# First block's gates moved from beside the last routing to the head of the dense stage, and every second row of the last stage added by VectorE

### What is the reference?

```python
def peer_ffn(h, w_q, sub_keys, u_tab, v_tab):          # blocks of 128 tokens
    def block(xb):
        q = (xb @ w_q).reshape(Tb, PEER_HEADS, 2, half)
        s = jnp.einsum('thpd,pkd->thpk', q, sub_keys)
        sv, si = lax.top_k(s, PEER_TOPK)                # 16 of 128 keys, two halves
        cand = sv[:, :, 0, :, None] + sv[:, :, 1, None, :]
        cv, ci = lax.top_k(cand.reshape(Tb, PEER_HEADS, PEER_TOPK * PEER_TOPK), PEER_TOPK)
        ...
        eidx = i1 * N_KEYS + i2                         # expert = first key * 128 + second key
        g = jax.nn.softmax(cv, axis=-1)
        u, v = u_tab[eidx], v_tab[eidx]
        a = jax.nn.gelu(jnp.einsum('thkd,td->thk', u, xb), approximate=False)
        return jnp.einsum('thk,thkd->td', g * a, v)
```

### Which lines change?

The first block's gates are scheduled from slot 770 to 800 and the second block's from slot 801 to 835, so both lie at the head of the dense stage; the dense product's phases follow from slot 836 instead of 812. `EARLY`, the number of `u` rows of step 3 that may use ten buffers instead of six, goes from 40 to 64. The transposed second keys lie in the used-up half of `g` instead of in `dots`, which the `u` sums of step 3 now write meanwhile. In the last stage VectorE adds the first 18 rows and every second of the others, 137 of 256 instead of 78.

```diff
--- before.py
+++ after.py
@@ -45,7 +45,7 @@
 ROWS, DIAG_RING = 12, 5
 
 BESIDE_HOTS, BESIDE_STREAM, STREAM = 10, 6, 3
-EARLY = 40
+EARLY = 64
 
 DIAG_LEAD, POOL_LAG = 2, 4
 
@@ -77,7 +77,7 @@
 def of_vector(m, r, slot):
 
     if m == STEPS - 1:
-        return r < ALONE or r % 4 == 3
+        return r < ALONE or r % 2 == 1
     n = slot // STAGE + 1
     lo, route, _ = beside(n)
     return r % 2 == 1 if lo <= slot < route else r % 16 == 15
@@ -287,7 +287,7 @@
 
     first = STAGE * DENSE_STEP
     out = []
-    for b, lo, hi in ((0, beside(DENSE_STEP + 1)[1] + 3, first + STAGE - 2), (1, first + STAGE + 2, first + STAGE + EARLY + 3)):
+    for b, lo, hi in ((0, first + STAGE + 2, first + STAGE + EARLY // 2), (1, first + STAGE + EARLY // 2 + 1, first + STAGE + EARLY + 3)):
         out += [(f"x{b}", lo), (f"xt{b}", lo), (f"xe{b}", lo)]
         for i in range(GROUPS_OF_FOUR + 2):
             at = lo + 1 + (hi - lo - 1) * i / (GROUPS_OF_FOUR + 2)
@@ -386,7 +386,7 @@
 
         gates = [arena[:, (1 - b) * KEYS * P:(2 - b) * KEYS * P].rearrange("p (i t) -> p i t", t=P) for b in range(2)]
         first_keyT, weightT = sb("first_keyT", [P, P]), arena[:, 2 * KEYS * P:2 * KEYS * P + P]
-        second_keyT = [dots[:, b] for b in range(2)]
+        second_keyT = [g[:, DENSE_STEP % 2, b * SLOTS:(b + 1) * SLOTS] for b in range(2)]
         hots = [rows[:, BESIDE_HOTS + i].rearrange("p (a t k) -> p a t k", a=2, t=FOUR) for i in range(2)]
         keys_int = rows[:, ROWS - 1, 0:2 * SLOTS].bitcast(u32).rearrange("p (a s) -> p a s", a=2)
         keys_of = rows[:, ROWS - 1, 2 * SLOTS:4 * SLOTS].rearrange("p (a s) -> p a s", a=2)
```

### Where does the old version spend its time?

One profiled execution on the slowest core, in us unless ns is written; L12 is line 12 of the kernel. 1 busy time (PEld: TensorE's weight loads), 2 busy tenths in 40 slices (PEclk: granted clock), 3 DMA queues, 4 the chain that ended last, 5 costly groups with the idle time before them and its releaser, 6 DMA issues.

```text
span 3503.0 us, 31738 instructions
## 1 busy us (share of the span) xinstructions
PE 2844.9 (81%) x9866; PEld 1750.9 (50%) x9866; DVE 2340.0 (67%) x5542; ACT 881.1 (25%) x2045; POOL 2086.7 (60%) x1803
## 2 busy tenths in 40 slices
PE   8887089999886688889887698886358999969898
PEld 7676066556442265546442286575345444424343
DVE  1328876885799576785889588779998566652222
ACT  2521123441111123332111124334365000001121
POOL 0000376776777776776777776562165566657776
PEclk9879599899999999889999997578656999989999
DMA  5112499999999999999999998785378999979998
GB/s 185 52 48 97 146 385 412 358 351 385 386 364 350 402 397 411 349 359 382 394 385 356 369 403 318 242 323 176 103 230 303 414 413 413 413 306 378 366 357 340
DMA packets 284359, 1122.65 MB, mean 320 GB/s; under 512 B 31521, under 2 KB 31649, under 8 KB 263201
## 3 DMA queue, kind: packets, MB, share of 16 engines
q0 software_dynamic: 258048, 939.64, 71.6%
q1 hardware_dynamic: 26144, 180.99, 13.1%
HBM read 1117.35 MB, written 3.15 MB: 320 GB/s over the span
## 4 chain that ended last, share of the span: by engine, by line
PE 43%; POOL 18%; DVE 11%; DMA 11%; issue 8%; ACT 2%; another core or an unknown queue 0%; ACTq 0%; DVEq 0%; POOLq 0%
POOL rows L1764 18%; PE acc L969 14%; DMA rows<-expert_v,idx 9%; PE bank L949 6%; PE acc L949 6%; PE bank L653 4%; PE bank L644 3%; DVE rows L1701 3%; DVE arena L1300 2%; DMA rows<-expert_u,idx 2%; PE bank L934 2%; PE bank L864 1%; PE bank L814 1%; DVE rows L1669 1%; PE bank L635 1%
## 5 line engine op out<-in xcount | busy, mean ns | idle before, releaser
L1764 POOL DMA_INDIRECT rows<-expert_u,idx x1024 | 1229.3, 1200 | 993.9 <-DVE dots L1701 386.7
L1701 DVE CUSTOM_DVE_ANT_0 rows<-rows,h 128x1024 f32<-128x1024 f32 x1024 | 1242.3, 1224 | 473.4 <-DMA rows<-expert_u,idx 430.4
L969 PE MATMUL acc<-rows,arena 128*128 128x512 f32 x2192 | 1070.8, 629 | 356.2 <-DMA rows<-expert_v,idx 294.7
L1764 POOL DMA_INDIRECT rows<-expert_v,idx x768 | 854.6, 1113 | 360.1 <-issue 205.2
L969 PEld LDWEIGHTS acc<-rows,arena 128*128 128x128 f32 x2192 | 410.0, 198 | 902.4 <-issue 836.7
L644 PE MATMUL bank<-arena 128*128 128x256 f32 x1792 | 420.1, 390 | 17.9 <-DVE arena L1300 16.8
L644 PEld LDWEIGHTS bank<-arena 128*128 128x128 f32 x1792 | 349.8, 197 | 95.2 <-issue 45.5
L1290 ACT ACTIVATE arena<-consts,wgt 128x128 f32<-128x128 f32 x548 | 208.4, 398 | 725.9 <-PE acc L969 437.6
L1720 DVE SCALAR_TENSOR_TENSOR later_X<-rows,wgt,later_X 128x1024 f32<-128x1024 f32 x149 | 191.3, 1284 | 289.3 <-DMA rows<-expert_v,idx 281.7
L653 PE MATMUL bank<-arena 128*128 128x256 f32 (+1 forms) x1280 | 281.5, 377 | 4.1 <-issue 2.9
L982 ACT ACTIVATE arena<-bank 128x256 f32<-128x256 f32 (+5 forms) x340 | 124.0, 383 | 602.9 <-PE bank L644 208.9
(11 more groups left out here) (203 smaller groups left out, 2555.8 us busy)
## 6 DMA issues: line engine op xcount, KB each, us to landing
arena<-weights SPq DMA_DIRECT2D x100, 1024.0 KB
rows<-expert_v SPq DMA_DIRECT2D x64, 1024.0 KB
rows<-expert_u,idx POOLq DMA_INDIRECT x1024
rows<-expert_v,idx POOLq DMA_INDIRECT x768
arena<-in_x SPq DMA_DIRECT2D x1, 1024.0 KB, 5.2
n2w_wide<-parameters SPq DMA_DIRECT2D x2, 512.0 KB
later_X<-in_x SPq DMA_DIRECT2D x1, 1024.0 KB, 7.8
out<-arena SPq DMA_DIRECT2D x1, 1024.0 KB
```

The costliest lines, as they stand in the source:

```text
L969: last = T.matmul(acc[:, at_h], diag[:, i % DIAG_RING], row[:, at_h], start=(at_t == by_tensor[0]), stop=(at_t == by_tensor[-1]))
L1701: made(V.tensor_tensor_reduce(out=row, in0=row, in1=h2[:], scale=1.0, scalar=0.0, op0=ALU.mult, op1=ALU.add, accum_out=dots[:, b % 2, at_s ...
L1764: pool.indirect_dma_start(out=rows[:, row, :], out_offset=None, in_=u_dram if kind == "u" else v_dram, in_offset=bass.IndirectOffsetOnAxis ...
```

### What were the times without the change?

| | |
|---|---|
| median of 3 runs | 3519.89 us (3517.72 to 3520.36) |
| profiled execution, its own time | 3504.9 us |
| its span in the trace | 3503.0 us |
| busy: TensorE, VectorE, GpSimd, ScalarE | 2844.9, 2340.0, 2086.7, 881.1 us |
| mean granted clock of TensorE | 0.882 |
| moved by DMA | 1122.65 MB, 320 GB/s over the span |

### Faster or slower?

The edit cost 1.5% of the run time.

The changed kernel takes 3570.56 us (median of 4 runs, 3566.93 to 3572.66) beside 3518.8 us for the kernel before: ratio 1.0154, 95% interval 1.0139 to 1.0168, so 52 us slower (49 to 59). The forecast was +33 us, 3553 us, range 3522 to 3585. The profiled execution of the changed kernel took 3572.66 us, with a span of 3570.9 us.

The account below looks back on a forecast made before the run. The prediction took VectorE to bound the last routing, ScalarE the head, and TensorE the dense product and last stage. It summed +88 - 35 = +53 us, then -20 us, to +33 us: 3553 us, range 3522 to 3585.

Parts of the forecast that it names:

- the same work costs more at the head than it frees in the routing: Head of the dense stage and last routing: a second block adds 88 us, the routing loses 35 us, together +53 us.
- the dense product behind it keeps its length: Dense stage: matmuls keep TensorE busy 100 of 100 us, so fewer u rows beside it don't shorten it.
- The step that failed: Last stage: TensorE is the limit; with every second row on VectorE, GpSimd's 20.6 us behind TensorE go, counted as -20 us.
- the next limit: Last stage, after TensorE's relief: GpSimd and the transfers, 266.6 + 68.5 us for 256 gathers, 335 us together.

### Why the direction held and the size fell short

The main cause of the 52 us is the first block's gates at the head of the dense stage, the stretch in which gates are made and the dense product over the `v` table has to wait for them. There they cost 89 us (the head grew from 90 to 179 us), while the routing that they left got only 34 us shorter. Moving the gates alone cost 57 us (51 to 64); the change of the last stage alone was worth 1 us (between 9 us faster and 2 slower).

- **That the same work costs more at the head than it frees in the routing** was forecast, +88 and -35 us, and measured, +89 and -34. In the routing VectorE is the limit, so only VectorE's share of the gates was paid there (35.9 us of one-hot rows), and ScalarE and TensorE did theirs in idle time. At the head no engine has that time for both blocks one after the other: ScalarE is busy 169.83 of 179 us, at 2.64 us for four tokens. With one of ScalarE's six instructions per group left out the head fell to 144 us and VectorE took over as its limit (143.09 of 144 us), which shows who set the pace.
- **That the dense product behind it keeps its length** was right: 442 us in both, TensorE busy all of it at full clock. Having fewer u rows beside it (DMA share 0.92 instead of 0.98) gave nothing back, so every microsecond of delay at the head is a microsecond at the end.
- **The step that failed is the last stage: 20 us less was forecast, and with the new share of additions alone the kernel's time moved by 1 us, where 20 is excluded.** Single traces have the stage at 382 us before and 376 after, but at 377 too with the gates moved and the old share, so hardly any of these 6 us can be put down to the share. The prediction took TensorE, busy 95% there, for the limit, and read the 20.6 us that GpSimd waited for buffers released by TensorE as a wait for TensorE's speed, which would go with a third of its work. The work did go (TensorE's busy time over the gathers fell from 311 to 235 us), but the wait is still 16.3 us, and with the waits for which the trace names no releaser it is 30.7 us where it was 32.6. TensorE now releases buffers late because rows come late: beyond the first wait of the stage it waits 74 us for rows where it waited 1. The rows come in at 365 GB/s before and 370 after, with DMA at 0.97 in both. The prediction did name GpSimd and the transfers as the next limit, but took them to leave room for the 20 us; a DMA share of 0.98 stood in one of its own rows, beside TensorE's 95%.
- **What holds the last stage** of the changed kernel is thus neither TensorE nor VectorE: with VectorE's additions halved the stage took 374 us instead of 376, and the rows still came at 372 GB/s. Nor do shorter transfers alone help: with half of each row gathered it took 393 us, and with the additions halved as well 372, as GpSimd then needs 1.49 and 1.33 us for a gather, and in the second case waits as well. That leaves the transfers and GpSimd's gathers as two limits of nearly the same height; no run relieved both at once, so this rests on ruling out the others and on the DMA share of 0.97. Why gathers of whole rows stop at 370 GB/s, where rows together with the streamed table reach 414 in the dense stage, stays open, and so does what delays single rows in that last run, with DMA only at 0.67.
- The traces of the two kernels differ by 68 us. 19 of them lie ahead of everything that the change touches; the times, 52 us (49 to 59) for the whole change and 57 (51 to 64) for the gates moved alone, show that they aren't the change's.

### What carries over to other kernels?

Before work is moved between stretches, ask of each engine it uses whether that engine is the limit in the stretch it leaves and in the one it enters: it is paid by the busiest engine of either, so gates that cost 34 us of VectorE's routing cost 89 us of ScalarE's head. Where an engine and DMA are both above 90% in a stage, as TensorE (0.95) and DMA (0.98) were here, relief of the one is worth at most the distance to the other, so the DMA share of the same window is read before a gain is counted. A wait put down to an engine is only that engine's fault if it wasn't itself waiting for the same transfer.

### What did the runs show of the hardware?

In the last stage a gather issued by GpSimd takes 0.94 us, and the next one starts 0.30 us later. But one that begins while VectorE runs an addition of two operands from on-chip memory (1.28 us) ends only about 0.82 us after that addition: 1.57 instead of 0.95 us in one case, in the run that gathered only half of each row. With VectorE's additions halved GpSimd's mean for a gather fell from 1196 to 1047 ns with half of each row, and from 1049 to 981 ns with whole ones.
